# Both ends of the up projection in a two-layer decoder step: low parts moved from GpSimd to VectorE, and the order of the first down units

**Profiler page.** The page is one execution under the profiler, slowest core; times in us unless marked ns, Lnnn a source line. Parts: engine busy times, 40 slices in busy tenths (PEclk is TensorE's granted clock), DMA queues, the critical chain, the costliest instruction groups (busy, mean ns, idle before and its releaser), DMA issues. The chain is left out here.

```text
span 2181.7 us, 40182 instructions
## 1 busy us (share of the span) xinstructions
PE 2123.4 (97%) x15743; PEld 1899.8 (87%) x15743; DVE 1304.9 (60%) x2125; ACT 964.7 (44%) x1933; POOL 486.6 (22%) x246
## 2 busy tenths in 40 slices
PE   7999999999999999999999999999999999999998
PEld 5899998656698999989988999976667989999898
DVE  4444654875548988871154618539555598888533
ACT  4223224965436656541132332268553366555312
POOL 0323443400031000043323334443000300000532
PEclk9999999999999999999999999999999999999999
DMA  9554332144342222335636343321342423332222
GB/s 312 162 157 95 93 78 71 49 118 120 88 156 84 81 85 86 90 97 158 192 118 194 75 102 87 79 80 54 118 120 88 137 71 89 96 88 78 78 84 84
DMA packets 344368, 234.13 MB, mean 107 GB/s; under 512 B 64492, under 2 KB 327461, under 8 KB 344188
## 3 DMA queue, kind: packets, MB, share of 16 engines
q1 hardware_dynamic: 342642, 229.26, 36.4%
q10 hardware_dynamic: 1546, 2.43, 0.4%
HBM read 223.15 MB, written 5.60 MB: 105 GB/s over the span
## 5 line engine op out<-in xcount | busy, mean ns | idle before, releaser
L1172 POOL TENSOR_TENSOR wlo<-raw,whi 128x1024 fp32r<-128x1024 f32 (+1 forms) x168 | 399.1, 2376 | 1596.6 <-ACT whi L681 1596.6
L1875 PE MATMUL PS<-h_hi,whi 128*128 128x288 f32 x1856 | 551.8, 297 | 2.1 <-issue 1.0
L1875 PE MATMUL PS<-h_lo,whi 128*128 128x288 f32 x1856 | 547.8, 295 | 0.0
L681 ACT ACTIVATE whi<-raw 128x1024 fp32r<-128x1024 f32 (+1 forms) x212 | 215.6, 1018 | 719.9 <-PE PS L1875 409.8
L1875 PE MATMUL PS<-h_hi,wlo 128*128 128x288 f32 x1280 | 377.9, 295 | 0.0
L1875 PEld LDWEIGHTS PS<-h_hi,whi 128*128 128x128 f32 x1856 | 350.5, 189 | 10.7 <-issue 8.5
L1875 PEld LDWEIGHTS PS<-h_lo,whi 128*128 128x128 f32 x1856 | 350.7, 189 | 0.2
L1875 PEld LDWEIGHTS PS<-h_hi,wlo 128*128 128x128 f32 x1280 | 241.5, 189 | 0.0
L2469 PE MATMUL PS<-act_lo,whi 128*128 128x288 f32 x704 | 209.5, 298 | 0.0
L1875 PE MATMUL PS<-h_hi,raw_lo 128*128 128x288 f32 x576 | 170.1, 295 | 0.0
L2469 PEld LDWEIGHTS PS<-act_lo,whi 128*128 128x128 f32 x704 | 134.8, 191 | 0.0
(11 more groups left out here) (355 smaller groups left out, 4870.0 us busy)
## 6 DMA issues: line engine op xcount, KB each, us to landing
pages<-cache_latent SPq DMA_DIRECT2D x256, 144.0 KB, 2.5
raw<-w_in SPq DMA_DIRECT2D x64, 512.0 KB, 4.1
raw<-w_up SPq DMA_DIRECT2D x48, 512.0 KB, 3.8
ada_ring<-w_ada SPq DMA_DIRECT2D x41, 512.0 KB, 4.7
raw<-w_down SPq DMA_DIRECT2D x32, 512.0 KB, 4.3
pair_w<-w_up SPq DMA_DIRECT2D x60, 256.0 KB, 3.0
ada_next<-w_ada SPq DMA_DIRECT2D x19, 512.0 KB, 4.3
ada_first<-w_ada SPq DMA_DIRECT2D x16, 512.0 KB, 10.2
```

The costliest lines, as they stand in the source:

```text
L681: nc.scalar.activation(whi[:, slot, 0:width(u)], raw[:, slot, 0:width(u)], ACT.Copy).then_inc(hi_ready.sem, 1)
L1172: nc.gpsimd.tensor_tensor(wlo[:, slot, 0:n], raw[:, slot, 0:n], whi[:, slot, 0:n].bitcast(F32), ALU.subtract).then_inc(lo_ready.sem, 1)
L1875: r = mm(PS[0:m, 2 * (j % pairs) + half, 0:HT], w, o[:, k0 + k, half * HT:half * HT + HT], start=(first and k == 0 and part is whi and o i ...
```

**Starting point.**

| what | value |
|---|---|
| median of three runs | 2179.62 us (2178.93 to 2180.32) |
| profiled execution, its own time | 2183.53 us |
| its span | 2181.7 us, mean granted clock 0.992 |
| TensorE busy | 2123.4 us (97%) |
| VectorE, ScalarE, GpSimd busy | 60%, 44%, 22% |
| a matmul of 288 columns, from one start to the next at full clock | 0.13 us |
| the four `hf` subtractions of layer 0 on VectorE, in order | 1.36, 1.36, 1.36, 3.37 us |
| first matmul of the second pair in layer 0 | at 733.68 us |
| low parts of a weight unit, on VectorE and on GpSimd | 1.22 us, 2.4 to 3.0 us |

**Computes.**

```python
# D_MODEL 1024, D_FF 2816, 512 prompt tokens + 8 x 8 sample tokens, DEPTH 2, float32
def _layer(x, c, ...):
    ...                                   # mixing sub-layer
    h2 = _rmsnorm(x, lw['g_ffn']) * (1 + sc2) + sh2
    z, conv_new = _causal_dwconv(h2 @ lw['w_up'], conv_prev, lw['w_conv'], lw['b_conv'])
    zg, zv = z[..., :D_FF], z[..., D_FF:]
    x = x + g2 * ((jax.nn.silu(zg) * zv) @ lw['w_down'])
```

**Modification.** At the opening, VectorE makes the low part of up unit 3 between the third and fourth token difference, takes the low parts for the factors ahead of the taps, and makes two joins ahead of taps and loop; ScalarE makes the high parts of `t1` and saves the first product earlier, and a small silu loads its table ahead of the first real one; TensorE waits for two token low parts ahead of S2, not three. At the end, VectorE makes all low parts of activations and of down units 0 to 3, tile by tile, and GpSimd begins with down unit 4. In the first down output TensorE alternates the token halves for each tile.

```diff
-POOL_TILES = (6, 7, 9, 11, 15)
...
                 t_high(2, hf[:, 4:8, HT:T], t2[0][:])
                 pair_hi_group(FIRST, 2)
-                silu(0)
                 act.wait_ge(t_sum.sem, t_sum.at(l, 4))
                 t_high(4, hf[:, 4:8, 0:HT], t4[0][:])
                 pair_hi_group(FIRST, 3)
-                evacuated(1, 0)
+                nc.scalar.activation(softm[:, 45:46], eps[:, 0:1], ACT.Silu)
                 act.wait_ge(unit_used.sem, unit_used.at(l, U_UP + 4))
                 t_high(1, hf[:, 0:2, 0:HT], t1_hi[:, 0:2])
                 t_high(1, hf[:, 2:4, 0:HT], t1_hi[:, 2:4])
+                silu(0)
+                save_first(FIRST)
+                hi(l, up_unit_of(3, 0), 0, 0)
+                evacuated(1, 0)
                 evacuated(1, 1)
-                hi(l, up_unit_of(3, 0), 0, 0)
                 silu(1)
                 for p in BLOCKED:
                     if p > FIRST:
                         evacuated(p - 1, 1)
-                    save_first(p)
+                        save_first(p)
...
-                for k in range(6, 12):
+                act_split(6)
+                act_split(7)
+                hi(l, U_DOWN + 1, 0, 1)
+                act_split(8)
+                act_split(9)
+                evacuated(KF - 1, 1)
+                for k in range(10, 16):
                     act_split(k)
-                evacuated(KF - 1, 1)
-                hi(l, U_DOWN + 1, 0, 1)
-                for k in range(12, KF):
+                hi(l, U_DOWN + 2, 0, 0)
+                for k in range(16, KF):
                     act_split(k)
...
-                pool.wait_ge(lo_ready.sem, lo_ready.at(l, U_UP + 3))
-                lo(l, U_UP + 3, 1)
-                pool.wait_ge(lo_ready.sem, lo_ready.at(l, U_DOWN))
-                lo(l, U_DOWN, 0)
-                act_rest(6)
-                act_rest(7)
-                act_rest(9)
-                lo(l, U_DOWN + 1, 1)
-                act_rest(11)
-                act_rest(15)
-                lo(l, U_DOWN + 2, 0)
-                for u in range(U_DOWN + 3, UNITS):
+                pool.wait_ge(lo_ready.sem, lo_ready.at(l, U_DOWN + 4))
+                for u in range(U_DOWN + 4, UNITS):
                     lo(l, u, u % 2)
...
                     v.tensor_tensor(b22, b22, b11, ALU.subtract).then_inc(t_sum.sem, 1)
+                    third_low(l, U_UP + 3)
                     v.drain()
                     v.tensor_tensor(b21, b21, b22, ALU.subtract).then_inc(t_sum.sem, 1)
...
                 pair_rest(FIRST, 0)
-                other_taps(0, 0)
                 t_low(1, t3[1][:], hf[:, 0:4, HT:T], t3[0][:])
                 t_low(2, t2[1][:], hf[:, 4:8, HT:T], t2[0][:])
-                other_taps(0, 1)
                 pair_rest(FIRST, 1)
-                product(0)
+                other_taps(0, 0)
                 t_low(3, t4[1][:], hf[:, 4:8, 0:HT], t4[0][:])
-                pair_rest(FIRST, 2)
-                other_taps(1, 0)
                 t_low(5, t1_lo[0][:], hf[:, 0:3, 0:HT], t1_hi[:, 0:3])
                 t_low(5, t1_lo[1][:], hf[:, 3:4, 0:HT], t1_hi[:, 3:4])
+                pair_rest(FIRST, 2)
+                join_u2(FIRST)
+                other_taps(0, 1)
+                product(0)
                 pair_rest(FIRST, 3)
+                join_u3(FIRST)
                 unit_rest(3, 0)
+                other_taps(1, 0)
                 for p in BLOCKED:
                     other_taps(p - 1, 1)
-                    join_u2(p)
+                    if p > FIRST:
+                        join_u2(p)
                     product(p - 1)
-                    join_u3(p)
+                    if p > FIRST:
+                        join_u3(p)
...
-                act_rest(4)
-                act_rest(5)
-                act_rest(8)
+                third_low(l, U_DOWN)
+                for k in range(4, 10):
+                    act_rest(k)
+                third_low(l, U_DOWN + 1)
                 other_taps(KF - 1, 1)
-                act_rest(10)
+                for k in range(10, 16):
+                    act_rest(k)
+                third_low(l, U_DOWN + 2)
                 product(KF - 1)
-                for k in (12, 13, 14, 16, 17, 18, 19, 20, 21):
+                for k in range(16, KF):
                     act_rest(k)
+                third_low(l, U_DOWN + 3)
...
                     if p == FIRST:
-                        pe.wait_ge(t_lo.sem, t_lo.at(l, 3))
+                        pe.wait_ge(t_lo.sem, t_lo.at(l, 2))
                     factor_products(p, S2, *sum2, 1)
...
-                    for half in range(2):
-                        for k in range(nk):
-                            if split and half == 0:
-                                pe.wait_ge(*act_low_done(l, k0 + k))
...
+                    for half, k in [(i % 2, i // 2) if split else divmod(i, nk) for i in range(2 * nk)]:
+                        if split and half == 0:
+                            pe.wait_ge(act_low.sem, act_low.at(l, k0 + k + 1))
...
```

More of the change, by code:

```diff
@@ L345, in build @@
     tap0, zconv, silud, prod = signal("tap0", 2 * KF), signal("zconv", 2 * KF), signal("silud", KF), signal("prod", KF)
-    act_high, act_low_d, act_low_p = signal("act_high", KF), signal("act_low_d", KF - len(POOL_TILES)), signal("act_low_p", len(POOL_TILES))
+    act_high, act_low = signal("act_high", KF), signal("act_low", KF)
     cl_T, cl_ev = signal("cl_T", 1), signal("cl_ev", 1)
@@ L380, in kept @@
         return part_sums[n - 1][:]
[L382 to L386, removed]
     passed = [nc.alloc_semaphore(f"passed_{e}") for e in ("act", "dve", "pe")]
@@ L1134, in _ @@
                 for w in range(22):
-                    hi(l, U_DOWN + 2 + w, 0, w % 2)
+                    if w > 0:
+                        hi(l, U_DOWN + 2 + w, 0, w % 2)
                     if w == 1:
@@ L1201, in _ @@
                     lo(l, U_OUT + 3 + 2 * i, 1)
-                def act_rest(k):
-                    pool.wait_ge(act_high.sem, act_high.at(l, k + 1))
-                    nc.gpsimd.tensor_tensor(act_lo[:, k, :], act_full[:, k, :], act_hi(k).bitcast(F32), ALU.subtract).then_inc(act_low_p.sem, 1)
-                pool.wait_ge(lo_ready.sem, lo_ready.at(l, U_UP + 3))
-                lo(l, U_UP + 3, 1)
-                pool.wait_ge(lo_ready.sem, lo_ready.at(l, U_DOWN))
-                lo(l, U_DOWN, 0)
-                act_rest(6)
-                act_rest(7)
-                act_rest(9)
-                lo(l, U_DOWN + 1, 1)
-                act_rest(11)
-                act_rest(15)
-                lo(l, U_DOWN + 2, 0)
-                for u in range(U_DOWN + 3, UNITS):
+                pool.wait_ge(lo_ready.sem, lo_ready.at(l, U_DOWN + 4))
+                for u in range(U_DOWN + 4, UNITS):
                     lo(l, u, u % 2)
@@ L1316, in third_low @@
                 dve.wait_ge(hi_ready.sem, hi_ready.at(l, u + 1))
-                v.tensor_tensor(wlo[:, 0, :], raw[:, 0, :], whi[:, 0, :].bitcast(F32), ALU.subtract).then_inc(lo_ready.sem, 1)
+                s, n = u % 2, width(u)
+                v.tensor_tensor(wlo[:, s, 0:n], raw[:, s, 0:n], whi[:, s, 0:n].bitcast(F32), ALU.subtract).then_inc(lo_ready.sem, 1)
             def residual(l, phase, gate, u0, units, m, s):
@@ L1747, in act_rest @@
                     dve.wait_ge(act_high.sem, act_high.at(l, k + 1))
-                    v.tensor_tensor(act_lo[:, k, :], act_full[:, k, :], act_hi(k).bitcast(F32), ALU.subtract).then_inc(act_low_d.sem, 1)
+                    v.tensor_tensor(act_lo[:, k, :], act_full[:, k, :], act_hi(k).bitcast(F32), ALU.subtract).then_inc(act_low.sem, 1)
                 weight_sums(FIRST)
@@ L2461, in act_products @@
                 def act_products(slot, nk, k0, j, first, last, split):
-                    for half in range(2):
-                        for k in range(nk):
-                            if split and half == 0:
-                                pe.wait_ge(*act_low_done(l, k0 + k))
[L2467 to L2470, removed]
+                    for half, k in [(i % 2, i // 2) if split else divmod(i, nk) for i in range(2 * nk)]:
+                        if split and half == 0:
+                            pe.wait_ge(act_low.sem, act_low.at(l, k0 + k + 1))
+                        for part, operands in ((whi, (act_hi(k0 + k), act_lo[:, k0 + k])), (wlo, (act_hi(k0 + k),))):
+                            for i, o in enumerate(operands):
+                                r = mm(PS[:, 2 * j + half, 0:HT], part[:, slot, 128 * k:128 * k + 128], o[:, half * HT:half * HT + HT],
+                                       start=first and k == 0 and part is whi and i == 0, stop=last and k == nk - 1 and part is wlo)
                     return r
```

**Effect.** Faster: a run takes 1.0% less time than it did.

The kernel takes 2157.36 us (median of four runs, 2157.08 to 2158.57) where it took 2179.69 us; the ratio is 0.9896, with a 95% interval of 0.9883 to 0.9908. The forecast was 2160 us.

What follows compares the result with a forecast made beforehand. TensorE was taken to bound the kernel, so only its stops and half-speed stretches could be won: 8.8 + 7.6 + 6.1 = 22.5 us, less 2.5 for possible added stops, gave 2160 us, range 2155 to 2169.

Steps and rivals of the forecast that it cites:

- The end is where most is won: End of the up projection: with GpSimd quiet, VectorE's low parts fall from 2.26 us to 0.7, just as TensorE needs them.
- The end is worth 7.6 us in layer 0 and 6.1 in layer 1: First down units: 4.5 us of stops and 3.1 of clock saved in layer 0, 4.4 and 1.7 in layer 1.
- 0.5 us of stops in the new kernel: First down units: TensorE stops assumed to remain after the change, 0.5 us.
- The clock's share: Half-speed stretches behind the stops at the first down units: 3.1 us saved in layer 0, 1.7 in layer 1.
- The opening is worth 4.4 us a layer: Up projection's opening: second factor 4.8 us earlier, VectorE's next low parts only 1.3 sooner, TensorE stopping about 1; 4.4 left.
- The slow token subtraction: Opening: the subtraction beside GpSimd falls from 3.37 us to its siblings' 1.36, paying for the weight low part taken over.
- Taking both token halves of a tile in turn: First down units: with this order VectorE's work, ending about 19 us after the last tap before it, comes just as needed.
- 2.5 us off for stops that a longer VectorE queue may add: Whole kernel: allowance of 2.5 us taken off the 22.5 us sum for stops from one longer VectorE queue.
- The other side: VectorE late for end weight units and second pair; stops past 11 us a layer, half speed following: 2186 us; slower: 0.03.
- the sum before the guess: Whole kernel: 8.8 us at the opening plus 7.6 and 6.1 at the end, 22.5 us, before 2.5 came off.

**Why the prediction came out right, and where its sum was off.**

The change saved 22.3 us, 2179.69 to 2157.36, where 20 were forecast. **Its main cause is that GpSimd stopped working beside VectorE at the end of the up projection.** A low part is what is left of a float32 tile when its high part is taken off. VectorE's low part of a 128x576 tile took 2.26 us there and takes 0.68 now. With GpSimd given seven subtractions on spare memory that nobody waits for, and everything else of the change kept, the low parts went to 2.07 us, back to 0.69 the moment GpSimd was through, and the kernel to 2179.2 us, 0.999 of the one before. That is a little more than the end had given, as VectorE is slowed there and makes GpSimd's old share too. Of 23.4 us that the traces show in the two stages, 17.3 are won at the end of the up projection and about 6 at its opening.

- *The end is where most is won, by VectorE's low parts getting short and TensorE not stopping in the first three down units.* Right. With the end part alone put into the kernel before, it took 2164.1 us beside 2182.0. From the first matmul of the first down unit to the first down result it is 18.4 us in place of 27.1 and 25.7, with no stop and a full clock.
- *The end is worth 7.6 us in layer 0 and 6.1 in layer 1.* Too little; it gave 9.4 and 7.9. Two terms were mis-sized. First, the cost of a stop was taken as its idle time. But behind each of the six stops the next matmul's start comes later than the idle time says, and the one after it 0.24 us later instead of 0.13 (0.41 behind the last). In the kernel before, layer 0:

```profile
956.19 0.29 PE L2469 MATMUL PS<-act_hi_t,wlo 128*128 128x288 f32 x1
957.44 0.40 PE L2469 MATMUL PS<-act_hi_t,whi 128*128 128x288 f32 x1 [0.96 <-POOL wlo L1172]
957.68 0.30 PE L2469 MATMUL PS<-act_lo,whi 128*128 128x288 f32 x1
```

A stop of 0.96 us put the starts 1.25 us apart, so it cost 1.25 + 0.24 less two regular spacings of 0.13, 1.23 us. That is 0.27 more for each, 1.6 us a layer. Second, I left 0.5 us of stops in the new kernel, and there were none; the first low part of unit 2 is ready about 0.5 us before TensorE, which does the conv state's transposes first, starts that unit. The clock's share had been set a little high: 24 matmuls 0.24 us apart in layer 0, which is 24 x 0.11 = 2.6 us and not 3.1, and 11 in layer 1, 1.2 and not 1.7. Stops 5.0, restarts 1.6, clock 2.6 make 9.2 of the measured 9.4 in layer 0; 4.9, 1.6 and 1.2 make 7.7 of 7.9 in layer 1.
- *The opening is worth 4.4 us a layer, since TensorE, 4.8 us ahead, has to stop 1 us for VectorE at the second pair.* The mechanism was right, the size too big. The sum doesn't fit its own words either: 4.8 less a stop of 1 is 3.8, and VectorE's low parts at 730.45 less 1.3, against the old start at 733.68, give 4.5 with a stop of 0.3. TensorE was 5.7 us ahead: the 3.3 us wait with its restart and half speed had cost 4.9, and 0.75 more came from a stop of 0.49 us for the low part of up unit 3, which is in no term of the sum. The second pair starts 3.7 and 4.05 us earlier, after a stop of 2.0 and 1.65 us. VectorE's low parts for it end at 729.5 in place of 730.45, and 0.4 of that the kernel had been ahead already, so 0.5 us sooner against the 1.3 in the sum. In layer 0 a gap of 0.43 us between two taps took part of it. Then the restart and two small hesitations behind the stop cost 0.8 us more, in which TensorE follows VectorE and ScalarE with no slack. Net the opening gives 2.9 and 3.3 us.
- *The slow token subtraction falls from 3.37 to 1.36 us and pays for the weight low part VectorE takes over.* Right: with that weight part back on GpSimd the subtraction took 3.37 again, and the second pair started 0.5 and 0.9 us later. The rest of the opening's gain, 3.2 us a layer, comes from the new order of VectorE's and ScalarE's queues together with TensorE's shorter wait; no run takes these apart.
- *Taking both token halves of a tile in turn lets VectorE keep up.* Right, but small: without it the changed kernel's first down tile took 1.5 and 1.2 us longer; put alone into the kernel before it gave 2.8 and 1.4, and that kernel kept 4.2 us of stops in layer 0.
- *2.5 us off for stops that a longer VectorE queue may add.* This term was a guess. No such stop came at the end; those at the opening are told above. The end was set 3.6 us too low and the opening 2.6 too high. That these two errors nearly cancel is luck: the sum before the guess, 22.5 us, lies by the measured 22.3 (23.4 in the two stages of the traces), and the forecast missed by 2.6 us, about the size of the guess.
- *The other side: VectorE, with everything on it, is late for each weight unit.* It did not come about. That loss does appear when GpSimd works beside it: with GpSimd making the seven subtractions that nobody uses TensorE waited 5.6 us for weight low parts and 2.5 for activations in layer 0.

The Trainium skill, "SBUF — State Buffer", section "Who interferes with whom", states that a VectorE instruction with two inputs in SBUF contends with a GpSimd instruction that reads SBUF, as its second input comes through the shared read interface, and that the shared ports are an exclusive lock. The traces agree: in the 15.7 us of GpSimd's seven subtractions VectorE got through seven too, and its 0.69 us low part took 1.96 to 1.99 us beside GpSimd's 576-wide instructions and 2.91 beside a 1024-wide one. In the kernel before, the taps, with two tensor inputs in SBUF as well, took 2.0 and 2.8 us for 0.83, and the product's first part 1.73 for 0.69.

**What to carry to other kernels.**

Moving work from VectorE to GpSimd when VectorE is the one being waited for can cost more than it takes off: here five of 22 tiles and three weight units on GpSimd made VectorE's own instructions about three times as long. Before such a split is kept, compare one instruction's length with GpSimd quiet and with it busy. In this kernel GpSimd is of use where VectorE has time to spare. And count a TensorE stop by the distance of the starts around it, restart and half-speed stretch included: six stops of 5.0 us cost 9.4 us here.

When an engine that bounds the kernel is let go earlier, ask at once what it reaches next. At the opening TensorE came 5.7 us sooner to the second pair and gave 2.0 of it back waiting for VectorE's queue, which was only 0.5 us earlier.

**What the runs showed of the hardware that was not expected.**

- The same stop doesn't always cost the same clock. Behind a stop of 3.31 us TensorE's granted clock was 0.53 over 3.2 us (the 1.2 GHz level for most of it). Behind the stops of 1.99 and 1.65 us at the second pair of the kernel after, with TensorE busy without a break before them, it was 1.00; behind the same 1.99 us in layer 0 of the changed kernel with GpSimd kept busy at the end, and TensorE busy just the same before it, it was 0.50 for 13 matmuls. Shorter stops close together were followed by half speed too: behind 0.96, 1.46 and 1.56 us within 6 us it stood at 0.50. What decides between the two these runs don't show.
- How long the half speed lasts differs where the last three stops are the same to 0.01 us: 24 matmuls in layer 0 and 11 in layer 1 of the kernel before, 14 and 24 with the opening alone changed. The first down tile's stretch spreads from 25.7 to 27.1 us with it.
- GpSimd pays too, but less: a 128x1024 subtraction of its own takes 2.40 us beside a quiet VectorE and 2.7 to 2.95 beside a busy one.
